# Outputs of the last three experts added by weighted one-hot products on TensorE, in a mixture-of-experts block

### What does this kernel compute?

```python
combine = jnp.sum(jax.nn.one_hot(idx, N_EXPERTS) * wts[..., None], axis=1)   # two weights per token
y = jnp.zeros_like(h)
for e in range(N_EXPERTS):
    y_e = (jax.nn.silu(h @ w1[e]) * (h @ w3[e])) @ w2[e]      # 1024x512, 1024x512, 512x1024
    y = y + combine[:, e:e + 1] * y_e
x_l = x_l + g2_l * y
return rmsnorm(x_l, final_g)
```

### What was edited?

- The order of widths becomes `[W, W] + 4 * [N, W] + [W, W, W] + 3 * [N]`: nine wide and seven narrow turns as before, the last three all narrow.
- Experts 0 to 12 of the order are stored and gathered as before; the four gathers wait for expert 12's store alone. The last one's own 64 rows, the sorting of the choices by it and their two stores are gone.
- For each of the last three experts and each half of the tokens, VectorE builds a 128 x 64 matrix, the routing weight where the token sits in the expert's window and 0 elsewhere (`pick_late`); TensorE transposes them (`turn_late`), ScalarE copies them out of PSUM.
- VectorE multiplies each late output by the channel gain on its way out of PSUM (`late_product`), and TensorE multiplies it by the transposed matrices and sums all three in four PSUM banks (`add_late`).
- Weighing and summing the gathered rows, with `x_lat`, stands in VectorE's program in the turn of expert 14 (`sum_rows`). Behind the last expert four adds from PSUM are left.
- The placing of rows moves from the turn of expert 1 to that of expert 2; `narrow_window` moves in SBUF so that `y_tok` is free earlier; a few semaphores are merged.

```diff
-FIRST_TURN = LISTED + 64
+FIRST_TURN = LISTED
+LATE = 3
-WIDTH = [WIDE, WIDE] + 6 * [NARROW, WIDE] + [WIDE, NARROW]
+WIDTH = [WIDE, WIDE] + 4 * [NARROW, WIDE] + [WIDE, WIDE, WIDE] + LATE * [NARROW]
...
+        STORED = EXPERTS - LATE
+        ROWS_BESIDE = WIDTH.index(NARROW)
+        LATE_BANK = (0, 1, 3, 7)
+        def late_out(q):
+            return y_out[q % 2][:, N:2 * N] if q == EXPERTS - 1 else y_out[q % 2][:, 0:N]
... SyncE
-            sp.wait_ge(s["y_copied"], 2 * EXPERTS)
-            for nh in range(2):
-                sp.dma_start(y_dram[LISTED:FIRST_TURN, nh * N:nh * N + N], y_out[1][NARROW * nh:NARROW * nh + NARROW, 0:N])\
-                    .then_inc(s["stored"], 16)
... GpSimd
-            for q in range(EXPERTS - 1):
-                if q + 3 < EXPERTS:
-                    take_window(q + 3)
+            for q in range(STORED):
+                take_window(q + 3)
...
             pool.wait_ge(s["rows_placed"], 1)
-            pool.wait_ge(y_stored[0], 16 * (EXPERTS // 2))
-            pool.wait_ge(y_stored[1], 16 * (EXPERTS // 2 - 1))
+            pool.wait_ge(y_stored[0], 16 * (STORED - STORED // 2))
+            pool.wait_ge(y_stored[1], 16 * (STORED // 2))
             for t in range(2):
                 token_rows(0, t, 0, LISTED).then_inc(s["first_rows"], 16)
-            pool.wait_ge(s["stored"], 32)
             for t in range(2):
-                token_rows(1, t, 0, FIRST_TURN).then_inc(second_rows[t], 16)
+                token_rows(1, t, 0, LISTED).then_inc(second_rows[t], 16)
... ScalarE
-                elif q:
+                elif q and q <= STORED:
                     narrow_copy(q - 1)
...
-            narrow_copy(EXPERTS - 1)
+                if q == STORED + 1:
+                    act.wait_ge(s["late_turned"], 1)
+                    act.copy(late_rows[:, 0:4, :].rearrange("p k n -> p (k n)"), bank[3][:, :]).then_inc(s["late_copied"], 1)
+                    act.copy(late_rows[:, 4:6, :].rearrange("p k n -> p (k n)"), bank[7][:, 0:256]).then_inc(s["late_copied"], 1)
... VectorE
+            def pick_late():
...
+                for j in range(LATE):
+                    for t in range(2):
+                        own.mark(dve.tensor_scalar(late_pick[:, j, t, :], slot_iota[:, 0:NARROW], late_at[:, 0, j, t:t + 1],
+                                                   late_at[:, 1, j, t:t + 1], ALU.is_equal, ALU.mult))
...
+            def late_product(q):
+                dve.wait_ge(s["unit_used"], DOWN_FIRST[q] + 2)
+                dve.wait_ge(y_stored[q % 2], 16 * ((STORED + 1 - q % 2) // 2))
+                dve.tensor_tensor(late_out(q), work_bank(q, 2)[:, :], gain_half[:, :], ALU.mult).then_inc(s["late_ready"], 1)
+            def sum_rows():
+                dve.wait_ge(s["first_rows"], 32)
+                for t in range(2):
+                    own.mark(weigh(0, t))
+                for t in range(2):
+                    dve.wait_ge(second_rows[t], 16)
+                    own.mark(weigh(1, t))
+                own.settle()
+                own.after(dve.tensor_tensor(y_tok[:, 0, :, :], y_tok[:, 0, :, :], y_tok[:, 1, :, :], ALU.add))
+                own.after(dve.tensor_tensor(y_tok[:, 0, :, :], y_tok[:, 0, :, :], x_lat, ALU.add))
...
-                if q == 1:
+                if q == ROWS_BESIDE:
                     place_rows()
+                    pick_late()
+                if q > STORED:
+                    late_product(q - 1)
+                if q == STORED + 1:
+                    sum_rows()
             narrow_act(EXPERTS - 1)
+            late_product(EXPERTS - 1)
...
-            dve.wait_ge(s["first_rows"], 32)
-            own.mark(weigh(0, 0))
-            own.after(weigh(0, 1))
-            own.mark(dve.tensor_tensor(x_lat, x_lat, y_tok[:, 0, :, :], ALU.add))
             for t in range(2):
-                dve.wait_ge(second_rows[t], 16)
-                own.after(weigh(1, t))
-                dve.tensor_tensor(x_lat[:, t, :], x_lat[:, t, :], y_tok[:, 1, t, :], ALU.add).then_inc(s["x2_ready"], 1)
+                dve.wait_ge(s["late_sum"], t + 1)
+                for nh in range(2):
+                    ins = dve.tensor_tensor(x_lat[:, t, nh * N:nh * N + N], y_tok[:, 0, t, nh * N:nh * N + N],
+                                            bank[LATE_BANK[2 * t + nh]][:, :], ALU.add)
+                ins.then_inc(s["x2_ready"], 1)
... TensorE
+            def turn_late():
+                pe.wait_ge(s["rows_placed"], 2)
+                pe.wait_ge(s["y_copied"], 2 * STORED)
+                for k in range(2 * LATE):
+                    into = bank[3][:, k * P:(k + 1) * P] if k < 4 else bank[7][:, (k - 4) * P:(k - 3) * P]
+                    for half in range(2):
+                        ins = mm(into[NARROW * half:NARROW * half + NARROW, :], late_pick[:, k // 2, k % 2, :], ident[:, :])
+                ins.then_inc(s["late_turned"], 1)
+            def add_late(j):
+                pe.wait_ge(s["late_ready"], j + 1)
+                pe.wait_ge(s["act_split"], STORED + 2)
+                pe.wait_ge(s["late_copied"], 2)
+                for t in range(2):
+                    for nh in range(2):
+                        rows_ = slice(NARROW * nh, NARROW * nh + NARROW)
+                        ins = mm(bank[LATE_BANK[2 * t + nh]][:, :], late_rows[rows_, 2 * j + t, :], late_out(STORED + j)[rows_, :],
+                                 j == 0, j == LATE - 1)
+                    if j == LATE - 1:
+                        ins.then_inc(s["late_sum"], 1)
             for q in range(EXPERTS):
...
                 up(q, 1)
+                if q == EXPERTS - 1:
+                    add_late(0)
                 if q:
                     down_of(q - 1)
+                if q == STORED + 1:
+                    turn_late()
             turn_of(EXPERTS - 1)
             down_of(EXPERTS - 1)
+            add_late(1)
+            add_late(2)
```

More of the change, by code:

```diff
@@ L54 @@
 RANKED = EXPERTS - FIXED
-WIDTH = [WIDE, WIDE] + 6 * [NARROW, WIDE] + [WIDE, NARROW]
+WIDTH = [WIDE, WIDE] + 4 * [NARROW, WIDE] + [WIDE, WIDE, WIDE] + LATE * [NARROW]
 RANK_AT = [WIDTH[FIXED:q + 1].count(WIDE) if WIDTH[q] == WIDE else WIDTH[FIXED:].count(WIDE) + WIDTH[FIXED:q + 1].count(NARROW)
            for q in range(FIXED, EXPERTS)]
-assert all(TOP * SEQ // r <= NARROW for r, w in zip(RANK_AT, WIDTH[FIXED:]) if w == NARROW) and WIDTH[-1] == NARROW
+assert all(TOP * SEQ // r <= NARROW for r, w in zip(RANK_AT, WIDTH[FIXED:]) if w == NARROW) and WIDTH[-LATE:] == LATE * [NARROW]
 COL_U, COL_V, COL_Q, COL_K, COL_VV, COL_Z = 0, D, 2 * D, 3 * D, 4 * D, 5 * D
@@ L160, in block_kernel @@
         order_mask = sb("before", [P, 3, PER_GROUP, PER_GROUP])
+        IOTA_AT = (nc.sbuf_base + 31) // 32 * 32
         slot_iota = sb("slot_iota", [P, N])
@@ L184, in block_kernel @@
         w_lo3 = nc.alloc_sbuf_tensor_at("w_lo3", [P, UNIT], F32R, offset=ZO_AT + 4 * UNIT)
+        PICK_AT = (nc.sbuf_base + 31) // 32 * 32
         pick = sb("pick", [P, 2, N], F32R)
@@ L216, in block_kernel @@
         window = [nc.alloc_sbuf_tensor_at(f"window{g}", [P, 2, KC, P], F32R, offset=LANE_AT + 8 * D * g) for g in range(2)]
-        narrow_window = [nc.alloc_sbuf_tensor_at(f"narrow_window{g}", [P, KC, NARROW], F32, offset=LANE_AT + 8 * D * g) for g in range(2)]
+        narrow_window = [nc.alloc_sbuf_tensor_at(f"narrow_window{g}", [P, KC, NARROW], F32, offset=PICK_AT + 4 * N * g) for g in range(2)]
         act_narrow = nc.alloc_sbuf_tensor_at("act_narrow", [P, 2, P], F32, offset=ACT_AT)
@@ L221, in block_kernel @@
         ranking = nc.alloc_sbuf_tensor_at("ranking", [P, 2, RANKED, RANKED], F32, offset=HIGH_AT + 14 * D)
-        late_place = nc.alloc_sbuf_tensor_at("late_place", [P, 2, EXPERTS], F32, offset=HIGH_AT + 13 * D + 256)
-        late_most = nc.alloc_sbuf_tensor_at("late_most", [P, 2], F32, offset=HIGH_AT + 13 * D + 512)
+        late_found = nc.alloc_sbuf_tensor_at("late_found", [P, 2, LATE, 2, RANKED], F32, offset=HIGH_AT + 13 * D + 256)
+        late_at = nc.alloc_sbuf_tensor_at("late_at", [P, 2, LATE, 2], F32, offset=HIGH_AT + 12 * D + 128)
+        late_pick = nc.alloc_sbuf_tensor_at("late_pick", [P, LATE, 2, NARROW], F32, offset=HIGH_AT + 14 * D + 512)
+        late_rows = nc.alloc_sbuf_tensor_at("late_rows", [P, 2 * LATE, P], F32, offset=HIGH_AT + 12 * D)
+        gain_half = nc.alloc_sbuf_tensor_at("gain_half", [P, N], F32, offset=IOTA_AT)
         w_lo4 = nc.alloc_sbuf_tensor_at("w_lo4", [P, UNIT], F32R, offset=VEC_AT + 4 * D)
@@ L346, in block_kernel @@
             "s_sum s_ready pair_free o_squared o_power o_scaled o_pair_turned o_gated o_rounded gated_ready stored "
-            "landed_mix landed_v landed_u landed_branch_gate landed_ada "
-            "landed_router "
+            "landed_mix landed_branch_gate "
+            "late_turned late_copied late_ready late_sum "
             " mix_copied v_moments v_power v_normed mix_sum sgu_ready branch_acted sgu_rounded sgu_split "
@@ L686, in load_v @@
```

(121 more changed lines are left out.)

### What did one profiled run look like?

One profiled execution on the slowest core, in us unless ns is written; L12 is line 12 of the kernel. 1 busy time (PEld: TensorE's weight loads), 2 busy tenths in 40 slices (PEclk: granted clock), 3 DMA queues, 4 the chain that ended last, 5 costly groups with the idle time before them and its releaser, 6 DMA issues. The chain is left out here.

```text
span 911.8 us, 16008 instructions
## 1 busy us (share of the span) xinstructions
PE 780.7 (86%) x6416; PEld 641.0 (70%) x6416; DVE 524.6 (58%) x778; ACT 429.0 (47%) x758; POOL 210.7 (23%) x367
## 2 busy tenths in 40 slices
PE   3998997899878998689787988985999989998980
PEld 2678875899758997589766878874776665666750
DVE  2597565357753576535445545668884464366725
ACT  2575743348423474244723325445754354345531
POOL 3113071103611136111340012010622212222112
PEclk9999999999999999999898999996999999999995
DMA  9967468436683366833859525873789999999954
GB/s 310 293 229 206 106 166 189 121 81 159 152 194 100 86 156 147 205 94 89 269 180 234 151 83 168 299 283 133 249 335 418 421 420 420 418 418 417 411 205 145
DMA packets 182678, 208.80 MB, mean 229 GB/s; under 512 B 50702, under 2 KB 155831, under 8 KB 169673
## 3 DMA queue, kind: packets, MB, share of 16 engines
q1 hardware_dynamic: 180249, 203.54, 68.5%
q0 software_dynamic: 2352, 4.20, 1.3%
HBM read 190.64 MB, written 21.27 MB: 232 GB/s over the span
## 5 line engine op out<-in xcount | busy, mean ns | idle before, releaser
L2410 PE MATMUL bank<-hT,half_hi 128*128 128x256 f32 (+1 forms) x1024 | 233.4, 323 | 12.0 <-DVE half_lo L1696 5.0
L2410 PEld LDWEIGHTS bank<-hT,half_hi 128*128 128x128 f32 x1024 | 171.2, 197 | 28.3 <-issue 8.2
L2410 PE MATMUL bank<-hT,half_lo 128*128 128x256 f32 (+1 forms) x512 | 161.9, 316 | 0.0
L1696 DVE TENSOR_TENSOR half_lo<-half_raw,half_hi 128x1024 fp32r<-128x1024 f32 x88 | 108.8, 1237 | 54.5 <-ACT half_hi L1124 54.1
L2142 DVE TENSOR_TENSOR w_lo<-raw,w_hi 128x2048 fp32r<-128x2048 f32 x36 | 84.1, 2348 | 72.5 <-ACT w_hi L1565 72.5
L2410 PE MATMUL bank<-lane 64*64 64x64 f32 (+2 forms) x2096 | 98.3, 230 | 22.6 <-issue 9.9
L2410 PEld LDWEIGHTS bank<-lane 64*64 64x64 f32 (+2 forms) x2096 | 89.8, 142 | 33.0 <-issue 16.2
L2410 PEld LDWEIGHTS bank<-hT,half_lo 128*128 128x128 f32 x512 | 100.5, 196 | 5.5
L1124 ACT CAST half_hi<-half_raw 128x1024 fp32r<-128x1024 f32 x88 | 92.2, 1048 | 24.8 <-PE bank L2410 7.0
L1565 ACT CAST w_hi<-raw 128x2048 fp32r<-128x2048 f32 x36 | 68.7, 1909 | 42.8 <-DMA raw<-in_w_e_dram 26.7
L1792 DVE SCALAR_TENSOR_TENSOR chan<-bank,conv_col,chan 128x508 f32<-128x508 f32 (+3 forms) x96 | 63.2, 658 | 9.4 <-ACT chan L1193 6.9
(11 more groups left out here) (362 smaller groups left out, 1369.7 us busy)
## 6 DMA issues: line engine op xcount, KB each, us to landing
raw<-in_w_e_dram SPq DMA_DIRECT2D x96, 1024.0 KB, 11.6
half_raw<-in_w_in_dram SPq DMA_DIRECT2D x64, 512.0 KB, 5.1
half_raw<-in_w_ada_dram SPq DMA_DIRECT2D x32, 512.0 KB, 5.1
raw<-in_w_ada_dram SPq DMA_DIRECT2D x8, 1024.0 KB, 11.5
dense<-staged SPq DMA_DIRECT2D x32, 128.0 KB, 4.5
half_raw<-in_w_proj_a_dram SPq DMA_DIRECT2D x8, 512.0 KB, 5.4
half_raw<-in_w_proj_b_dram SPq DMA_DIRECT2D x8, 512.0 KB, 4.1
half_raw<-in_w_out_dram SPq DMA_DIRECT2D x8, 512.0 KB, 8.0
```

The costliest lines, as they stand in the source:

```text
L1696: dve.tensor_tensor(half_lo[m % HBUF][:, :], half_raw[n % HRING][:, :], half_hi[m % HBUF][:, :].bitcast(F32), ALU.subtract).then_inc(s["ha ...
L2410: return nc.tensor.matmul(dst, lhsT, rhs, start=start, stop=stop)
```

### How long did it take before?

| | before |
|---|---|
| median of 3 runs | 916.32 us (910.34 to 919.56) |
| profiled execution, its own time | 913.37 us |
| span in the profile | 911.8 us |
| TensorE busy | 780.7 us (86%) |
| VectorE busy | 524.6 us (58%) |
| ScalarE busy | 429.0 us (47%) |
| GpSimd busy | 210.7 us (23%) |
| mean granted TensorE clock | 0.958 |
| HBM read, written | 190.64 MB, 21.27 MB |

### What did the forecast say?

The weight stream was taken to bound the expert stage, before a serial tail. Last weight 884, down projection 886, last add 891 instead of 904.59, norm's tail kept: 13.6 us off the median of 916.3 gives 903 us, range 896 to 911.

### What happened to the run time?

The kernel now needs 1.1% more time.

The changed kernel takes 924.88 us (median of 4 runs, 922.69 to 928.82) against 914.18 for the kernel before (median of 4 runs): a ratio of 1.0109, 95% interval 1.0066 to 1.0151. It is slower by 1.1%, where 903 us was forecast. The profiled execution took 924.13 us, its span is 922.5 us.

What follows compares the result with a forecast made beforehand.

Steps and rivals of the forecast that it cites:

- the stream of weights bounds the stage: Expert stage: the weight stream sets the pace, DMA share 1.01 at 409 GB/s, with TensorE also busy all the time.
- a serial tail behind the last product: Behind the last product: gathers landing at 894.83, weighing and adding on VectorE, and the closing norm from 904.61 us.
- Their estimated cost in the stream: Gathers of 2.1 MB in the saturated stretch push the last weight back by 5.1 us, to about 882.5.
- The last weight was to land at 884: End of the weight stream: 882.5 after the gathers, plus about 1.5 us of idle stream from wide experts, gives 884.
- the last down projection to end at 886: After the last weight at 884: half a narrow down projection, about 2 us, ends at 886 (before: 886.54).
- the strongest way to the slower side: VectorE sums gathers ahead of expert 14's copy; slow gathers plus a dry ring give 920 us; slower by over 1%: 0.06.
- Four wide experts in a row: Wide block: TensorE falls some 4 us or more behind, and the seven-unit ring may leave the stream idle about 1.5 us.
- Most of the adding was to leave the path: Tail behind the last product: copy, store, gather, weighing and most adding go; four PSUM adds (2.7 us) stay.
- Four one-hot products: Behind the last down projection, after VectorE's product from PSUM (0.68 us): four one-hot products take about 1.4 us.

### Why was the prediction wrong?

The main cause, shown: in the changed kernel VectorE executes the weighing and summing of the gathered rows ahead of a 0.42 us copy that expert 14's down projection needs. It waits 16.2 us for the gathers and works 9.6 us, and TensorE is idle for 18.4 us, from 878.7 to 897.1. With the sums moved behind the last expert's output, and nothing else changed, the kernel took 915.5 us instead of 924.9: from 1.1% slower (ratio 1.0109, 1.0066 to 1.0151) to no measurable difference from the kernel before (0.9986, 0.9954 to 1.0019).

Point by point:

- That the stream of weights bounds the stage, and that store, gather and weighing are a serial tail behind the last product, held for the kernel before. The gathers did leave the tail. Their estimated cost in the stream, 5.1 us from 2.1 MB at 409 GB/s, was not tried alone.
- The last weight was to land at 884 and the last down projection to end at 886. This is the step that failed: the sum put what VectorE's program order costs TensorE at nothing. In the changed kernel the last weight landed at 889.7 and the last down projection ended at 909.8. With the sums put behind the last output and the placing of rows one expert later, the two were at 883.9 and 885.9, so the sum for stream and TensorE was that of a kernel in which VectorE holds nobody up. That it came out so closely is partly luck: counted from the start of the expert stage the last weight landed 6.5 us later than in the kernel before, where 5.1 for the gathers and 1.5 for the wide experts were summed, but the hole of the wide experts was larger than 1.5 us (below), so at least one other term was off too.
- That VectorE executes the sums ahead of the copy for expert 14 stood in the prediction only as the strongest way to the slower side, to 920 us, if the gathers crawled and the ring ran dry in the wide block. Both conditions came true, and the kernel still ended 5 us above that figure. A gather landed a median 13.9 us after its issue beside the saturated stream, against 5.5 with the DMA engines nearly free; I had sized the transfers by their bytes alone, not by how long each would take to land. The Trainium skill's page "PSUM — Partial Sum Buffer" (section "Engine vs sequencer instructions") says that VectorE's queue is strictly first in, first out; by that rule, the trace agrees, the 0.42 us copy stands behind all 25.8 us of waits and sums.
- The placing of rows in the turn of expert 2 was left out of the sum altogether. It grew from 4.9 to 7.7 us, by the building of the one-hot matrices and by a copy of 0.42 us that took 2.03, and stands ahead of the copy that expert 2's down projection waits for. TensorE idles for 3.9 us and then needs 6.3 us instead of 3.7 for the down projection, at half the clock; so the ring's slots come free late, and the stream falls to 123 GB/s for 5 us and to 331 and 340 in the two stretches of 5 us behind: worth 5.5 us of stream. Moved to a gap of VectorE one expert later, with nothing else changed, the last weight landed 5.9 us earlier, and the time fell by 0.4%, 3.7 us, of which the overlap of the two intervals leaves the size open.
- Four wide experts in a row were to cost about 1.5 us. The stream's hole there (395, 226 and 364 GB/s in three stretches of 5 us) is worth 3.3 us; it goes when the wide experts come in pairs, but its time alone wasn't separated.
- Most of the adding was to leave the path. In neither place that was tried is it free: ahead of the copy it holds TensorE, and behind the last output its 9.4 us are in the open, with 1.2 us behind them for the test of the branch for overloaded experts. That is why even the kernel with the sums last and the placing later gains 0.5% over the kernel before and not the 1.5% forecast. Sums cut in pieces, each behind a copy that TensorE waits for, weren't tried; in that kernel the gathers landed between 874.3 and 884.8 us and the last down projection ended at 885.9, so some of the weighing could fit ahead of it, but not all of the sums.
- Four one-hot products were to take about 1.4 us behind the last output. The products of two experts lie there, not of one, 16 instructions and 3.7 us, but VectorE's product of the last output runs beside the first half, and the adds begin before the last of them ends. From the last down projection to the first add the changed kernel took 2.8 us, where 2.3 were summed with the product from PSUM and the handing over: a small miss.

### What carries over to other kernels?

Work moved "beside" a busy stage goes into some engine's program order, and every later instruction of that engine inherits its waits. Before moving it, name the next instruction behind it, who waits for that one, and when the moved work's own input lands under the load of that stage, not under the load of the tail it came from. In a stage bound by a stream through a ring, a stall of the consumer that empties the ring moves the end of the stream: here 3.9 us of idle TensorE and 2.7 us of slower products behind it went with a last weight that landed 5.9 us later.

### What did the runs show of the hardware?

- Indirect gathers of 128 rows of 4 KB landed a median 5.5 us after their issue with nearly nothing beside them (kernel before) and a median 13.5 to 13.9 us (five kernels) beside the weight loads, with 416 GB/s moved in the changed kernel. The weight loads beside them took long as well: the changed kernel's last four landed 12.1 to 16.7 us after issue, where the kernel before has a median of 11.7 and a longest of 14.0 in the expert stage. The Trainium skill's page "DMA: Bandwidth & Descriptors" (section "SWDGE vs HWDGE vs iDMA") says that each DMA engine takes turns between the queues of the two kinds; both kinds slowing together agrees with it, though no run here tells the cause apart.
- In the idle stretches the granted clock of TensorE fell to 0.50, the 1.2 GHz level, and it still stood there for the first products behind them. Behind the 18.4 us hold of the last experts, eight one-hot matmul instructions took 3.79 us at that level; behind TensorE's continuous work sixteen took 3.70 us at 2.4 GHz. The hold so cost some 1.9 us more than its own length in these alone. Behind the 3.9 us of idle time at 691 us, a down projection took 6.33 us against 3.65 without the stall.
- A copy of 64 x 512 values took 2.03 us on VectorE, its twin 0.42, when GpSimd was in a window copy (692.07 to 693.96). In the kernel with the sums last and the placing later, where no window copy of GpSimd ran beside them, both took 0.42. The Trainium skill's page "SBUF — State Buffer" (section "Who interferes with whom") says that when a VectorE copy in a two-port mode meets a GpSimd operation, the one that issues second is fully blocked for the whole of the other's instruction; the copy's end, 694.2, which is 0.3 us behind the end of GpSimd's, agrees.
